# A mixture of experts whose experts are processed in an order computed on the chip

## The edit

Each expert gets a rank by its number of tiles (ties by its number); experts 0, 1 and 2 take the first three places whatever their sizes. Ranks from 3 on are dealt out by turns: place 3 is the largest, 4 the smallest, 5 the second largest, and so on. The start of each expert's tiles, the row `meta` (now by place, with the expert's number as a third entry) and the weights that SyncE loads follow the places. Ranks and sums are computed by VectorE with tables of 32x32 entries per partition, and once more on one partition for `meta`. The number of tiles and the work in each stay as they are.

```diff
@@ -104,7 +104,8 @@
 C_IDENT, C_TRI, C_IOTA4, C_IOTA32, C_CNT, C_FLIP = 0, 128, 256, 260, 292, 356
 C_IOTA = C_FLIP + P
 C_ROW, C_QUARTER = C_IOTA + NG, C_IOTA + NG + 2 * NT
-C_END = C_QUARTER + 1
+C_KEY = C_QUARTER + 1
+C_END = C_KEY + NE
 
 
 def float_constants():
@@ -119,6 +120,8 @@
     for k in range(2):
         c[:, C_ROW + NT * k:C_ROW + NT * (k + 1)] = 2 * t + k + 1
     c[:, C_QUARTER] = np.arange(P) // T
+    c[:, C_KEY:C_KEY + NE] = NE - 1 - np.arange(NE)
+    c[:, C_KEY:C_KEY + RING] = 100000 - 4096 * np.arange(RING)
     for g, w in enumerate(WINDOWS):
         c[:, C_CNT + g * PAD:C_CNT + (g + 1) * PAD] = 1.0 / np.minimum(np.arange(1, PAD + 1), w)
     return c
@@ -234,6 +237,8 @@
         hot_pos = view(E0 + 768, 2 * NT, NE)
         at_row = view(E0 + 2560, 2 * NT, T)
         at_tile = view(E0 + 4096, 2 * NT, NG)
+        by_pair = view(E0 + 4096, NE, NE)
+        by_place, weigh = view(E0, NE, NE), view(E0 + 1024, NE, NE)
         empty_at, row_at = view(E0 + 2560, NG), view(E0 + 2696, NG)
         row_int, even_int = view(E0 + 2832, NG, dt=i32), view(E0 + 2200, NG, dt=i32)
 
@@ -269,6 +274,7 @@
         t8 = sb("t8", [P, 12, NT])
         gate_w = sb("gate_w", [P, NT, 2])
         counts = sb("counts", [P, 4, NE])
+        ranking = sb("ranking", [P, 4, NE])
         meta = sb("meta", [1, NE, 4], i32)
         total = sb("total", [1, 1], i32)
         gather_now = [sb(f"gather_now{j}", [P, 1], i32) for j in range(2)]
@@ -476,6 +482,7 @@
 
                     tiles_through = sp.value_load(meta[0:1, ds(e - 2, 1), 1:2], min_val=1, max_val=MOST)
                     downs = sp.to_reg(tiles_through + 1)
+                    chosen = sp.value_load(meta[0:1, ds(e, 1), 2:3], min_val=0, max_val=NE - 1)
                     landed = [sp.to_reg(16 * (first[slot] + turn_ + 1)) for slot, kind, turn_ in in_flight]
                     for k in range(3):
                         slot, kind, _ = in_flight[k]
@@ -484,7 +491,7 @@
                             sp.wait_ge(m.gate_up, tiles_through)
                         if k == 2:
                             sp.wait_ge(m.down, downs)
-                        load_weights(e, b, k)
+                        load_weights(chosen, b, k)
 
                 sp.wait_ge(lists, l + 1)
                 with sp.Fori(1, NE // RING) as er:
@@ -1423,9 +1430,26 @@
                 r(nc.vector.tensor_scalar(ntile, cnt, 1.0 / T, 31.0 / 64, ALU.mult, ALU.add))
                 r(nc.vector.tensor_scalar(ntile, ntile, ROUND, None, ALU.add))
                 r(nc.vector.tensor_scalar(ntile, ntile, -ROUND, 2.0, ALU.add, ALU.max))
-                r(nc.vector.tensor_tensor_scan(out=upto, data0=ones[:, 0:NE], data1=ntile, initial=0.0,
-                                               op0=ALU.mult, op1=ALU.add))
-                tt(tmpc, upto, ntile, ALU.subtract)
+                rank, place, low, high = (ranking[:, j, :] for j in range(4))
+
+                def inner(a):
+                    return a.unsqueeze(1).to_broadcast([a.shape[0], NE, NE])
+
+                def outer(a):
+                    return a.unsqueeze(2).to_broadcast([a.shape[0], NE, NE])
+
+                r(nc.vector.scalar_tensor_tensor(out=low, in0=ntile, scalar=float(NE), in1=const[:, C_KEY:C_KEY + NE],
+                                                 op0=ALU.mult, op1=ALU.add))
+                tt(by_pair, inner(low), outer(low), ALU.is_gt)
+                red(rank, by_pair, ALU.add)
+                r(nc.vector.tensor_scalar(low, rank, 2.0, 3.0, ALU.mult, ALU.subtract))
+                r(nc.vector.tensor_scalar(high, rank, -2.0, 2.0 * NE + 2.0, ALU.mult, ALU.add))
+                tt(low, low, high, ALU.min)
+                r(nc.vector.tensor_scalar(high, rank, RING - 1.0, None, ALU.min))
+                tt(place, low, high, ALU.max)
+                tt(by_pair, outer(place), inner(place), ALU.is_gt)
+                tt(by_pair, by_pair, inner(ntile), ALU.mult)
+                red(tmpc, by_pair, ALU.add)
                 for k in range(2):
                     tt(hot_pos[:, NT * k:NT * (k + 1), :], hots[:, NT * k:NT * (k + 1), :], pos, ALU.mult)
                 red(pos_k, hot_pos, ALU.add)
@@ -1445,8 +1469,19 @@
                                             in0=const[:, C_IOTA:C_IOTA + NG].unsqueeze(1).to_broadcast([P, NT, NG]),
                                             in1=at_k[:, NT * k:NT * (k + 1)].unsqueeze(2).to_broadcast([P, NT, NG]),
                                             op=ALU.is_equal).then_inc(one_hots, 1)
-                r(nc.vector.tensor_copy(meta[0:1, :, 0], ntile[0:1]))
-                r(nc.vector.tensor_copy(meta[0:1, :, 1], tmpc[0:1]))
+                numbers = const[0:1, C_IOTA:C_IOTA + NE]
+                at_place, weighed = by_place[0:1], weigh[0:1]
+                tt(at_place, inner(place[0:1]), outer(numbers), ALU.is_equal)
+                tt(weighed, at_place, inner(ntile[0:1]), ALU.mult)
+                red(low[0:1], weighed, ALU.add)
+                tt(weighed, at_place, inner(numbers), ALU.mult)
+                red(high[0:1], weighed, ALU.add)
+                r(nc.vector.tensor_tensor_scan(out=upto[0:1], data0=ones[0:1, 0:NE], data1=low[0:1], initial=0.0,
+                                               op0=ALU.mult, op1=ALU.add))
+                tt(place[0:1], upto[0:1], low[0:1], ALU.subtract)
+                r(nc.vector.tensor_copy(meta[0:1, :, 0], low[0:1]))
+                r(nc.vector.tensor_copy(meta[0:1, :, 1], place[0:1]))
+                r(nc.vector.tensor_copy(meta[0:1, :, 2], high[0:1]))
                 r(nc.vector.tensor_copy(total[:], upto[0:1, NE - 1:NE]))
 
                 dve.wait_ge(listed, once)
```

## The program it belongs to

```python
def hier_moe(h, wg1, bg1, wg2, bg2, w_gate, w_up, w_down):
    ...
    gp, gidx = lax.top_k(g_prob, 1)                 # one of 4 groups
    ...
    ev, eidx = lax.top_k(e_sel, TOP_K)              # two of its 8 experts
    weight = jax.nn.softmax(ev, axis=-1) * gp
    expert = gidx * EXPERTS_PER_GROUP + eidx
    return routed_experts(xf, expert, weight, w_gate, w_up, w_down).reshape(B, S, D)

def routed_experts(xf, expert, weight, w_gate, w_up, w_down):
    ...
    def expert_block(args):
        xe, e = args
        return (jax.nn.silu(xe @ w_gate[e]) * (xe @ w_up[e])) @ w_down[e]
    ...
```

## The kernel as it stood

| | before |
|---|---|
| time, median of 3 runs | 2376.97 us |
| time, lowest and highest | 2375.95 and 2384.83 us |
| time of the profiled execution | 2384.09 us |
| span of the profiled execution | 2382.3 us |
| mean granted TensorE clock | 0.948 of full speed |
| TensorE busy | 2116.7 us (89%) |
| VectorE busy | 712.7 us (30%) |
| line 818, gate and up products, busy | 657.7 us |
| line 830, down products, busy | 344.3 us |
| HBM read | 589.52 MB |
| DMA rate from 1000 to 1100 us, amid the experts of layer 0 | 411 GB/s |

### One profiled run, no edit

One profiled execution on the slowest core, in us unless ns is written; L12 is line 12 of the kernel. 1 busy time (PEld: TensorE's weight loads), 2 busy tenths in 40 slices (PEclk: granted clock), 3 DMA queues, 4 the chain that ended last, 5 costly groups with the idle time before them and its releaser, 6 DMA issues. The chain is left out here.

```text
span 2382.3 us, 53081 instructions
## 1 busy us (share of the span) xinstructions
PE 2116.7 (89%) x21318; PEld 1152.9 (48%) x21319; DVE 712.7 (30%) x1540; ACT 436.4 (18%) x1309; POOL 455.0 (19%) x736
## 2 busy tenths in 40 slices
PE   5999999999978499999999995999949999999982
PEld 2444555555545255555545543444535555555541
DVE  0345554555555411111111115152341111111113
ACT  1222233333333011111111112110101111111110
POOL 0000000000000033334334340000013343434331
PEclk9999999999989699999999996999969999999996
DMA  7756665455411679999998517000066979999995
GB/s 257 260 193 239 221 211 204 168 193 180 175 45 51 286 294 416 414 414 408 403 419 332 211 36 310 0 3 27 36 262 239 400 305 392 419 411 401 415 406 236
DMA packets 155445, 612.87 MB, mean 257 GB/s; under 512 B 22648, under 2 KB 25040, under 8 KB 136944
## 3 DMA queue, kind: packets, MB, share of 16 engines
q1 hardware_dynamic: 129072, 572.18, 61.2%
q0 software_dynamic: 17664, 33.64, 3.9%
q10 hardware_dynamic: 8640, 6.09, 0.8%
HBM read 589.52 MB, written 36.97 MB: 263 GB/s over the span
## 5 line engine op out<-in xcount | busy, mean ns | idle before, releaser
L818 PE MATMUL psum<-arena 128*32 128x256 f32 x11264 | 657.7, 386 | 44.5 <-issue 22.4
L818 PEld LDWEIGHTS psum<-arena 128*32 128x32 f32 x11264 | 379.2, 111 | 264.5 <-issue 66.7
L670 PE MATMUL psum<-arena 128*128 128x512 f32 x1024 | 457.5, 601 | 1.0 <-DVE arena L1175 1.0
L830 PE MATMUL psum<-arena 128*32 128x256 f32 x5696 | 344.3, 382 | 1.7 <-ACT arena L1103 1.7
L1492 DVE TENSOR_TENSOR arena<-arena,psum 128x128 f32<-128x128 f32 x176 | 50.7, 288 | 941.5 <-ACT arena L1100 941.5
L670 PEld LDWEIGHTS psum<-arena 128*128 128x128 f32 x1024 | 193.3, 193 | 223.8 <-issue 223.7
L830 PEld LDWEIGHTS psum<-arena 128*32 128x32 f32 x5696 | 166.8, 109 | 123.3 <-issue 29.5
L1582 POOL DMA_INDIRECT arena<-normed,gather_now x182 | 191.5, 1052 | 139.9 <-POOL gather_now L1578 139.9
L1560 POOL MEMSET scatter_now<- 128x1 int32 x4 | 0.3, 103 | 1117.7 <-DVEq L358 1117.7
L1594 POOL DMA_INDIRECT expert_out<-arena,scatter_now x178 | 185.6, 1043 | 144.5 <-POOL scatter_now L1591 136.0
L595 PE MATMUL psum<-const,arena 128*128 128x128 f32 x660 | 157.8, 314 | 54.8 <-DVE arena L566 32.3
(11 more groups left out here) (148 smaller groups left out, 1370.7 us busy)
## 6 DMA issues: line engine op xcount, KB each, us to landing
arena<-in_w_gate SPq DMA_DIRECT2D x64, 2048.0 KB, 10.8
arena<-in_w_up SPq DMA_DIRECT2D x64, 2048.0 KB, 10.8
arena<-in_w_down SPq DMA_DIRECT2D x64, 2048.0 KB
arena<-in_w_qkv SPq DMA_DIRECT2D x48, 2048.0 KB, 8.1
arena<-in_w_o SPq DMA_DIRECT2D x14, 2048.0 KB, 8.0
arena<-expert_out SPq DMA_DIRECT2D x16, 1024.0 KB, 10.1
arena<-in_x SPq DMA_DIRECT2D x4, 1024.0 KB, 12.9
normed<-arena ACTq DMA_DIRECT2D x8, 512.0 KB, 7.3
```

Of the source, the lines that this page charges most:

```text
L670: last = nc.tensor.matmul(product_bank(unit), src[:, c, :], w_ring[loaded % RING][:, c, :], start=c == 0, stop=c == KD - 1)
L818: last = nc.tensor.matmul(psum[T * q:T * (q + 1), BANK * GATE_UP:BANK * GATE_UP + 2 * QF], xT[:, k % 2, T * (k // 2):T * (k // 2 + 1)], pa ...
L830: last = nc.tensor.matmul(psum[T * q:T * (q + 1), BANK * DOWN:BANK * DOWN + QW], hiddenT[:, T * c:T * (c + 1)], wslot[b][2][:, c, QW * q:Q ...
```

## On the chip

Run time stayed within half a per cent, up by 0.3%.

The kernel became a little slower. The ratio of its time to that of the kernel before is 1.003, with a 95% interval of 1.0016 to 1.0045; on 2377 us that is 7 us (3.8 to 10.7). The median of 7 runs is 2387.8 us (2383.19 to 2392.42), against 2376.97 us (2374.28 to 2385.57) for 7 runs of the kernel before. The two medians lie 10.8 us apart, at the far end of that interval; the runs of one kernel spread over 9 to 11 us. The profiled execution took 2387.8 us and its span is 2385.6 us.

The account below looks back on a forecast made before the run. The prediction took TensorE as the limit among the experts nearly all the time, and VectorE's added work as exposed on the router's path. Gain 14 us, cost 19.5 us: 2377 + 5.5 = 2382.5 us, predicted as 2382 us, range 2372 to 2394 us.

Parts of the forecast that it names:

- a price of 19.5 us: On the router's path, where nothing else runs, VectorE's added operations cost 9.6 us per layer, about 19.5 us in all.
- a gain of 14 us: Among the experts, a better order shortens TensorE's waits for weights in both layers, 14 us in all, 12 us in layer 0.
- the direction: Whole kernel: slower by 5.5 us, within half a per cent; chance of slower by over 0.5% 0.20, faster 0.06.
- the term for layer 0: Among the experts of layer 0, TensorE's waits for weights go, 12 us.
- the one for layer 1: Among the experts of layer 1, TensorE's wait for weights of 7.7 us stays or shrinks to some 5 us.
- the operations behind the one-hot matrices: On the router's path, five large VectorE operations and three short ones, about 7 us, 4.5 us hidden in the listing wait.
- all that an order can give back: Among the experts, weight waits of 12.2 us in layer 0 and 7.7 us in layer 1, 19.9 us, bound any gain.
- the step that failed: In layer 1, large experts first idle the transfers; the last load comes no earlier, and the 7.7 us wait doesn't grow.
- this idling: In layer 1, transfers idling early behind the largest experts, the strongest way to slower: 10 us more than now, 2395 us.

## Review

### Why the prediction came out as it did

The forecast was 2382 us, 5.5 us slower than before, from a price of 19.5 us and a gain of 14 us. The kernel became 7 us slower. The price and the direction held; of the gain, the term for layer 0 was too small, and the one for layer 1 had the wrong sign.

- **The main cause: VectorE's added work stands on the router's path, where nothing runs beside it, and costs more than the order gives back.** With every expert put back at its own number and the added work kept, the kernel was 14 us slower than before (10 to 18), and by its stages 19 us. The time from the tile counts to the first expert product grew by 9.7 us in layer 0 (23.6 to 33.4 us) and by 9.0 us in layer 1; 9.6 us each were forecast. The ten operations over 32x32 entries took 1.21 or 1.22 us each. The forecast also had right that the operations behind the one-hot matrices, which compute `meta`, show only in part: VectorE had waited 4.5 us there for the listing, and that wait is gone. The Trainium skill, page "VectorE: DVE Perf Modes", section "The TRN2 errata", gives (N+151)/0.96 ns for a float32 `tensor_tensor` add over N elements; by that, 1024 elements would take 1224 ns, an estimate. The trace agrees, with 1.22 us for each `tensor_tensor` here, and it shows the same for the reductions.
- **Layer 0: the wait goes, as forecast, but it was worth more.** The forecast counted the 12 us of TensorE's waits for weights and held that, with the 7.7 us of layer 1, they are all that an order can give back. They went to nothing, and the experts took 16.2 us less (588.9 to 572.6 us). The rest is clock. Behind the three longer waits of the kernel before (2.28, 2.32 and 4.29 us) the next 64 products took 5.35, 5.35 and 4.95 us, and 3.66 us elsewhere; in the stretch with the second of them (1172.00 to 1178.35 us) the granted clock was 0.73 of full speed. In all, the gate and up products of layer 0 were busy for 340.7 us before and for 334.4 us after. Of these 6.3 us, 4.7 are those three tiles. The other 1.6 are the first tile of the layer (6.52 against 4.92 us), which isn't the order's doing: with the same operations ahead of it, it took from 4.91 to 6.59 us. Against it stand 2.3 us more of short gaps, which take the place of waits where a new expert begins (10.5 against 12.8 us). So 12.2 + 6.3 - 2.3 = 16.2 us.
- **Layer 1: the step that failed.** The forecast said that the wait of 7.7 us would stay or shrink to some 5 us, since pairs of three and two tiles keep TensorE for 31 us while their loads take 33. It rose to 11.7 us, and the experts took 4.5 us more. The pairs of three and two came out as forecast, 31.4 us each. What the forecast left out is that they don't reach to the end: dealt out by size, the pairs run down from 5+2 to 3+2, and the last eight places hold two tiles each, as the last eight numbers did before. Such a pair keeps TensorE for 24.4 us and wants 33 us of transfers. All four waits stand in that run, behind 2270 us.
- **Why the wait grew.** The run of eight small experts at the end is the same in both kernels; what differs is how far the transfers are ahead when it begins. From the gate load of its first expert to that expert's first product 31.7 us passed before and 28.6 us after. Within the run this lead falls by about 4 us with each expert, and where it runs out TensorE waits: each product behind a wait in this run began 15.4 to 17.0 us after its gate load was issued. The lead was lost at the front. While TensorE works on the large experts there, the ring of three slots is full and the transfers idle. The gate load of place 15 was issued 257.9 us after the layer's first product, that of expert 15 before 252.1 us. The last gate load came 4.7 us later after the first product than before, and the end of the layer 4.5 us later. The forecast had named this idling but counted no loss for it.
- **That the order makes the wait is shown in both directions.** With the same operations and an order that spreads the large experts over layer 1, the wait was gone and its experts took 537.9 us, 13.9 us less than in the changed kernel and 9.4 us less than in the kernel before. With the large experts last and the small ones at the front, the last load came 31 us earlier, but the wait was 16.8 us. A run of small experts is harmless as long as the lead lasts: five of them in a row passed without a wait in the spread order, and in the reversed one the seventh was the first to wait.
- **The sum.** 9.7 + 9.0 of price, -16.2 in layer 0, +4.5 in layer 1: 7.0 us. That this is close to the forecast is in part luck: layer 0 gained 4.2 us more than the 12 forecast, layer 1 lost 4.5 us where about 2 were to be gained, and the two errors mostly cancel. With the change in layer 0 alone the kernel was 9 us faster than before (ratio 0.9964, 0.995 to 0.9977).

### What to carry to other kernels

An order of jobs over a small ring of buffers is judged by how far the loads are ahead at each job, and not by the sum. A job that computes for less time than its load takes uses up some of that lead. A large one gives it back only until the ring is full; after that, the loads idle and the time is lost. So small jobs may follow each other as long as the lead lasts (here about 4 us of it for each), and large ones are worth most where the lead is low. Dealing largest and smallest by turns spends the large ones early, and where most jobs are small it ends in a run of small ones. What a stage can gain is the waits that it has, plus what the clock loses behind them, as layer 0 shows; if the order has to be computed where nothing else runs, each operation there is paid in full unless it covers a wait. So price and gain are compared stage by stage, as the same change gained in one layer and lost in the other.

### What the runs showed of the hardware

A short wait can cost TensorE more than its length. These are windows of the changed kernel, each row one stretch (us, busy time and instructions of each engine, granted clock, DMA share, GB/s): the first is the tile behind a wait of 4.49 us for weights, the second the next tile.

```profile
2277.90:2284.00 6.10, 6.10 (x65) 3.20 (x66) 0.00 (x0) 0.00 (x1) 0.28 (x1) 0.60 1.05 432
2286.00:2292.00 6.00, 6.00 (x103) 3.25 (x99) 0.91 (x3) 0.83 (x3) 2.47 (x4) 1.00 0.97 396
```

The granted clock was 0.60 of full speed in the first and 1.00 in the second, so most of the first stretch ran at the lower of the two levels, 1.2 GHz. Not every wait does this. In the same stage:

```profile
2277.90 6.04 PE L825 MATMUL psum<-arena 128*32 128x256 f32 x64 [4.49 <-DMA arena<-in_w_up]
...
2293.33 3.66 PE L825 MATMUL psum<-arena 128*32 128x256 f32 x64 [0.82 <-DMA arena<-in_w_up]
...
2310.13 5.29 PE L825 MATMUL psum<-arena 128*32 128x256 f32 x64 [4.57 <-DMA arena<-in_w_up]
...
2325.80 3.66 PE L825 MATMUL psum<-arena 128*32 128x256 f32 x64 [1.80 <-DMA arena<-in_w_up]
```

The two waits of about 4.5 us cost 2.4 and 1.6 us more in the products behind them (6.04 and 5.29 against 3.66 us), and those of 0.82 and 1.80 us cost nothing more. The same division holds for all 33 waits for weights in the profiles of this study. Behind each of the 15 up to 1.87 us long the next 64 products took 3.66 us, and behind each of the 18 from 2.06 us on they took 4.95 to 6.49 us.
